# Low-rank products of an RWKV layer, paired in halves of the TensorE array

**Profile.** The page is one execution under the profiler, slowest core; times in us unless marked ns, Lnnn a source line. Parts: engine busy times, 40 slices in busy tenths (PEclk is TensorE's granted clock), DMA queues, the critical chain, the costliest instruction groups (busy, mean ns, idle before and its releaser), DMA issues.

```text
span 2273.9 us, 54683 instructions
## 1 busy us (share of the span) xinstructions
PE 2061.1 (91%) x23459; PEld 1896.9 (83%) x23459; DVE 1483.2 (65%) x2211; ACT 977.8 (43%) x1660; POOL 546.5 (24%) x934
## 2 busy tenths in 40 slices
PE   4999987999999787899989798899979899879998
PEld 3898876999878775899979777899958888679997
DVE  3685464897367556499645674899367755548963
ACT  2551134554456503455535433555346411345553
POOL 7000000453024111046201450266000200004530
PEclk9899998999989978899999887999979899989999
DMA  3430113454424413255535253354424201224552
GB/s 91 145 124 22 32 34 110 149 167 161 132 88 136 120 56 91 81 163 166 166 120 159 90 168 102 111 167 161 137 90 155 77 22 32 62 82 156 163 165 85
DMA packets 272112, 257.77 MB, mean 113 GB/s; under 512 B 30708, under 2 KB 267222, under 8 KB 271870
## 3 DMA queue, kind: packets, MB, share of 16 engines
q1 hardware_dynamic: 221472, 219.49, 30.1%
q10 hardware_dynamic: 45870, 20.44, 3.4%
q0 software_dynamic: 4528, 14.33, 2.3%
HBM read 235.69 MB, written 18.54 MB: 112 GB/s over the span
## 4 chain that ended last, share of the span: by engine, by line
PE 54%; DVE 6%; ACT 3%; issue 2%; ACTq 1%; POOL 0%; DVEq 0%; POOLq 0%
PE wide L537 7%; PE wide L539 7%; PE wide L538 7%; PE bank L537 7%; PE bank L539 6%; PE bank L538 6%; DVE arena L2519 3%; PE wide L548 2%; PE wide L737 1%; PE wide L722 1%; PE wide L734 1%; ACT arena L1744 1%; DVE arena L2516 1%; PE bank L488 1%; PE wide L488 1%
## 5 line engine op out<-in xcount | busy, mean ns | idle before, releaser
L2519 DVE TENSOR_TENSOR w_lo<-ring,w_hi 128x2048 fp32r<-128x2048 f32 (+1 forms) x208 | 477.6, 2297 | 323.7 <-ACT w_hi L1744 309.0
L537 PE MATMUL wide<-arena_rounded,w_hi 128*128 128x288 f32 x1632 | 498.2, 305 | 50.5 <-DVE arena_rounded L2519 34.2
L538 PE MATMUL wide<-arena_rounded,w_hi 128*128 128x288 f32 x1632 | 490.8, 301 | 0.0
L537 PE MATMUL bank<-arena_rounded,w_hi 128*128 128x288 f32 x1632 | 490.0, 300 | 0.0
L539 PE MATMUL wide<-arena_rounded,w_lo 128*128 128x288 f32 x1632 | 489.7, 300 | 0.0
L538 PE MATMUL bank<-arena_rounded,w_hi 128*128 128x288 f32 x1632 | 485.0, 297 | 0.0
L539 PE MATMUL bank<-arena_rounded,w_lo 128*128 128x288 f32 x1632 | 483.8, 296 | 0.0
L1744 ACT ACTIVATE w_hi<-ring 128x2048 fp32r<-128x2048 f32 (+1 forms) x208 | 391.6, 1884 | 141.4 <-PE bank L539 71.4
L537 PEld LDWEIGHTS wide<-arena_rounded,w_hi 128*128 128x128 f32 x1632 | 315.8, 194 | 63.7 <-issue 40.4
L2516 DVE SCALAR_TENSOR_TENSOR arena<-arena,pv 128x304 f32<-128x304 f32 (+2 forms) x512 | 302.1, 599 | 24.9 <-ACT arena L1744 9.4
L538 PEld LDWEIGHTS wide<-arena_rounded,w_hi 128*128 128x128 f32 x1632 | 316.3, 194 | 0.4
(11 more groups left out here) (486 smaller groups left out, 2717.2 us busy)
## 6 DMA issues: line engine op xcount, KB each, us to landing
ring<-in_ffn_w_up SPq DMA_DIRECT2D x88, 1024.0 KB, 5.1
ring<-in_ffn_w_down SPq DMA_DIRECT2D x32, 896.0 KB, 4.7
ring<-in_rwkv_w_rkv SPq DMA_DIRECT2D x24, 1024.0 KB, 5.1
ring<-in_ffn_w_down SPq DMA_DIRECT2D x16, 1024.0 KB, 5.1
ring<-in_gdn_w_in SPq DMA_DIRECT2D x16, 1024.0 KB, 5.7
ring<-in_hgrn_w_in SPq DMA_DIRECT2D x16, 1024.0 KB, 5.5
ring<-in_rwkv_w_o SPq DMA_DIRECT2D x8, 1024.0 KB, 5.2
sraw<-in_state_rwkv_wkv POOLq DMA_DIRECT2D x32, 128.0 KB, 3.0
```

The costliest lines, as they stand in the source:

```text
L537: nc.tensor.matmul(out, wh, xh, start=first, stop=False)
L538: nc.tensor.matmul(out, wh, xl, start=False, stop=False)
L2519: return V.tensor_tensor(out, a, b, op)
```

**Old kernel.**

- time, median of 3 runs (lowest to highest): 2259.79 us (2259.02 to 2283.25)
- span of the profiled execution: 2273.9 us
- TensorE busy: 2061.1 us, 91%
- VectorE busy: 1483.2 us, 65%
- ScalarE busy: 977.8 us, 43%
- GpSimd busy: 546.5 us, 24%
- share of TensorE in the chain that ended last: 54%
- HBM read: 235.69 MB, 112 GB/s with the writes over the span

**Task.**

```python
mixed = x[None] + (prev - x)[None] * P['rwkv_mix'][j][:, None, None, :]
xr, xw, xk, xv, xa, xg = (mixed[s] for s in range(6))
...
w_log = -jax.nn.softplus(-(P['rwkv_w0'][j] + jnp.tanh(xw @ P['rwkv_w1'][j]) @ P['rwkv_w2'][j]).astype(jnp.float32)) - 0.5
a = jax.nn.sigmoid(P['rwkv_a0'][j] + (xa @ P['rwkv_a1'][j]) @ P['rwkv_a2'][j])
...
g = jax.nn.sigmoid(xg @ P['rwkv_g1'][j]) @ P['rwkv_g2'][j]
```

**Change tried.** The products of w1 and a1 alternate, in the left and the right 64 columns of the array, into the two partition halves of one bank. One hidden tile of 128 partitions holds both results: tanh in the lower half, a copy in the upper. a2 is loaded into partitions 64 to 127 of the slab; w2 and a2 alternate in the upper and the lower 64 rows of the array, into two banks. VectorE makes mixes 3 and 4 alternately by tile, and ScalarE takes the sigmoids of w2 and a2 alternately.

```diff
             if kind == "wa2":
                 return [(slot[0:64, 0:1024], A["rwkv_w2"][key[1]]),
-                        (slot[0:64, 1024:2048], A["rwkv_a2"][key[1]])]
+                        (slot[64:128, 0:1024], A["rwkv_a2"][key[1]])]
...
-                kw = linear_slab(lambda k, q: w1[:, k, :], lambda k: S[5][:, k, :], 1, ("w1", j), "mix_ready", m=64)
-                ka = linear_slab(lambda k, q: a1[:, k, :], lambda k: S[0][:, k, :], 1, ("a1", j), "mix_ready", m=64)
-                free_after(filled["scalar"], ka + 1)
+                b = lin_bank()
+                pe.wait_ge(*freed(b))
+                for k in range(KC):
+                    pe.wait_ge(sem("mix_ready"), after(pe, "mix_ready", 2))
+                    nc.tensor.matmul(bk[b][0:64, 0:T], w1[:, k, :], S[5][:, k, :], start=(k == 0), stop=(k == KC - 1))
+                    mm = nc.tensor.matmul(bk[b][64:128, 0:T], a1[:, k, :], S[0][:, k, :], start=(k == 0), stop=(k == KC - 1))
+                mm.then_inc(filled["scalar"], 1)
+                kw = result("scalar", b)
+                free_after(filled["scalar"], kw + 1)
                 pe.wait_ge(drained["scalar"], kw + 1)
                 for c in range(KC):
-                    linear_slab(lambda k, q: sl2[0:64, c * P:(c + 1) * P], lambda k: hidden[0][0:64, :], 1, ("w2", j, c), nk=1)
-                pe.wait_ge(drained["scalar"], ka + 1)
-                for c in range(KC):
-                    k2 = linear_slab(lambda k, q: sl2[0:64, 1024 + c * P:1024 + (c + 1) * P],
-                                     lambda k: hidden[1][0:64, :], 1, ("a2", j, c), nk=1)
+                    bs = [lin_bank(), lin_bank()]
+                    for q, rows in enumerate(HALF):
+                        pe.wait_ge(*freed(bs[q]))
+                        mm = nc.tensor.matmul(bk[bs[q]][:, 0:T], sl2[rows, c * P:(c + 1) * P], hidden[0][rows, :],
+                                              start=True, stop=True)
+                        mm.then_inc(filled["scalar"], 1)
+                        k2 = result("scalar", bs[q])
                 free_after(filled["scalar"], k2 + 1)
...
-                evac(hidden[0][0:64, :], ACT.Tanh, m=64)
-                evac(hidden[1][0:64, :], m=64)
+                act.wait_ge(filled["scalar"], take())
+                fn(hidden[0][0:64, :], psb()[0:64, 0:T], ACT.Tanh)
+                fn(hidden[0][64:128, :], psb()[64:128, 0:T], ACT.Copy).then_inc(drained["scalar"], 1)
+                act.wait_ge(drained["scalar"], n_taken["n"])
                 for c in range(KC):
                     evac(S[6][:, c, :], ACT.Sigmoid, pcol("w0", j, c))
-                for c in range(KC):
                     evac(S[1][:, c, :], ACT.Sigmoid, pcol("a0", j, c))
...
                 for c in range(KC):
                     mix(S[5][:, c, :], 3, c).then_inc(signal("mix_ready"), 1)
-                for c in range(KC):
                     mix(S[0][:, c, :], 4, c).then_inc(signal("mix_ready"), 1)
```

**Effect.** The edit saved 0.91% of the run time.

Over 13 runs of each kernel the changed one took 2250.86 us in the median (2244.33 to 2257.24) and the kernel before 2274.9 us (2259.02 to 2283.25). The ratio is 0.9909 with a 95% interval of 0.9887 to 0.9932: about 20.7 us less (0.0091 x 2274.9), within 1%. The profiled execution of the changed kernel has a span of 2254.5 us against 2273.9.

The account below looks back on a forecast made before the run. Around the change TensorE was taken to wait by turns for VectorE, ScalarE and itself. 4.7 us earlier in each of two RWKV layers gives 9.4 us, taken as 9.5 us off, for 2250 us, range 2241 to 2261.

Parts of the forecast that it names:

- Column pairs keep up with the mixes: w1 and a1 products: side by side, the eight pairs end near 52 us instead of 54.8; w2 starts 1.4 us earlier.
- The doubt whether halves overlap at this width: Passes of 288 columns: overlap called likely but not shown; 64-column quarter-array passes took 44 ns each, these at most 69 ns.
- ScalarE sets the pace of w2 and a2: Second half of the stage: 16 sigmoids at 0.515 us take 8.2 us from near 55.4, so g1 starts near 63.
- the passes "crawl": Late w2 and a2 passes take 2.12 us for four; paired row halves need about half, under 1.03 us for two sigmoids.
- what follows merely starts as much earlier: g1 and the k products behind it: k follows 4.7 us earlier like g1, since TensorE is solid there.
- The way to the other side: Pairs run one behind the other: nothing saved, evictions exposed for about 1 us a layer, time 2262 us.

**Why the prediction met the time but forecast half of the gain.**

**The main cause.** In the kernel before, TensorE's clock falls to 0.50 (1.2 GHz) during the w2 and a2 products, which use 64 of the 128 rows one after the other, and stays there into g1: about 13.6 us a layer in its first profile. In the changed kernel, with the row halves side by side, it falls too but is back at 1.00 when g1 begins. That brings most of the gain.

Eight profiles, of these two kernels and of variants with some or all of the pairing taken out, have two RWKV layers each. From the first w2 to the first k product it took 13.1 to 13.6 us in the ten layers in which the clock was at 1.00 when g1 began, six of them without row pairs, and 18.0 to 19.6 us in the six in which it was at 0.50. The change saves 6.32 and 5.92 us on this way, of the 7.98 and 7.66 us that it brings in its two layers; the other 1.66 and 1.74 us are the earlier start of w2, which the column pairs bring: it came 8.6 to 9.1 us after the first mix in all six layers with the columns paired, and 10.0 to 11.0 us in the eight that make and use the mixes in the order of before.

What keeps the clock is less sure. With all pairing taken out and the second products run over all 128 rows, one after the other (they add both hidden halves, so the result is another), the clock stayed at 1.00, and the first k product started 7.15 and 6.72 us earlier than before; the whole kernel took 0.9951 (0.9920 to 0.9982) of its time. Columns paired as in the change and the second products over full rows gave 0.9888 (0.9842 to 0.9934), the same as the change within the intervals.

**The time.** Forecast were 2250 us, in 2241 to 2261, and 9.5 us less than before; 2250.86 us were measured. But 13 runs put the kernel before at 2274.9 us, not at the 2259.79 us of its first three (all 13 include them), so the gain is about 20.7 us, twice the forecast. The starting point was 15.1 us too low and the gain 11.2 us too small; that the absolute number came so near is luck.

**Column pairs keep up with the mixes: right.** They were to end w1 and a1 with the mixes and to start w2 1.4 us earlier; it starts 1.66 and 1.74 us earlier. (Before the change TensorE ended 3.8 us after the last mix, not 3.7 as the forecast has it.) The doubt whether halves overlap at this width is settled: passes of 0.69 us start 0.04 us apart, and a pair follows every 0.48 us.

**ScalarE sets the pace of w2 and a2, and g1 starts 4.7 us earlier: right, a little small.** g1 starts 5.38 and 5.35 us earlier, and ScalarE is busy for 1.03 us of each 1.07 us from one pair of sigmoids to the next. One reading in it was off: half of 2.12 us is 1.06, not under the 1.03 us of two sigmoids. What the pace hangs on is the step from start to start, 1.92 us for four passes (63.71 to 65.63 in the trace of before), and half of that is 0.96. The Trainium skill, page "TensorEngine Tiling (Array Packing)", section "PSUM Bottleneck", warns that tiling speeds up TensorE but not PSUM evacuation, which may become the bottleneck; the trace agrees, with ScalarE, which evicts these products, busy for 2.84 us of 3.00.

**That the passes "crawl", and that what follows merely starts as much earlier: here the forecast failed.** The 2.12 us for four passes were taken as a cost to be halved by pairing, not as a clock that could come back. The first forecast term missed is g1 itself: 4.15 us instead of 6.74 and 6.46, with not one of its instructions changed. That is 2.3 to 2.6 us a layer which the sum left out. It also misread what pairing does. Where the clock held, the unpaired products were as fast from w2 to g1 (9.22 us with the columns alone paired) as the pairs (9.23 and 9.61), since ScalarE is the limit either way. Pairing pays because at 0.50 a pair still keeps up with ScalarE (2.84 us busy of 3.00, against 1.59 to 1.62 with unpaired half-row products), and because the clock comes back before g1, as it did in four of four layers with row pairs.

The Trainium skill, page "TensorE: Matmul & The Clock Gate", section "Why this matters for your kernels", says that a single matmul over 32 rows takes as long as one over 128, and that the gain is in tiles running together. On the first the trace agrees for 64 rows: at clock 1.00 four passes took 1.13 us over 64 rows and over 128. On the second the measurement decides otherwise here: with the pairs taken out and the rows filled, 12.9 of the 15.6 us were saved between w2 and k without any tiles running together.

**The way to the other side**, pairs that run one behind the other, did not happen in the changed kernel. When it was made so, with the new order kept, the time was 0.9995 (0.9968 to 1.0023) of before, near the 2262 us that were named for it against the first 2259.79. But not everything went that way: in its one profile, in the first layer the clock held and k started 5.5 us earlier than before, in the second it fell and k started 0.8 us later.

**What stays open.** The stages account for 15.6 us of the 20.7 (interval 15.5 to 25.7); the rest lies in stretches that the change does not touch, and may be scatter. In the two profiles the DeltaNet layer, untouched, differs by 2.5 us (315.0 against 312.5 between the norms at its ends), and the work ahead of the first layer by 1.3 us. Half-row products, run one after the other, lost the clock in six of eight profiled layers, and full-row products in none of four; so that the idle rows are the reason is likely but rests on few layers, and what tips the clock was not found. Nor were full-row products tried that pad with zeros and so keep the result; whether these would hold the clock is not shown.

**What to carry to other kernels.**

When passes take twice their usual time, read the granted clock of that stretch before counting passes: a product behind it, unchanged, may be paying too. Products that leave half of the array's rows idle cost as much time a pass as full ones, and here most of them lost the clock as well; pairing or filling the rows is worth trying even where another engine sets the pace. For a change under 1%, read the stage in the trace and take more than three runs of the kernel before.

**What the runs showed of the hardware.**

- TensorE was granted 0.50 while its records filled every window (3.00 us of 3.00) with 64-row products of 288 columns, and for some 5 us of g1 behind them, about 13.6 us on end in the first profile of before. With 128-row products of the same length and spacing it was granted 1.00 from w2 to k, in four layers of four.
- The same instruction stream got either level: with half-row products in one order, the first layer ran at 1.00 and the second at 0.50, and k started at 24.79 and 30.69 us.
- A pass over 64 rows and one over 128 rows take the same time, 1.13 us for four at 1.00 where none waited.
- At 0.50, row halves side by side kept ScalarE busy for 2.84 us of 3.00 with evictions; half-row products one after the other, 1.59 to 1.62 us.
